# A hybrid attention layer on eight cores: row squares summed through PSUM, a shorter chain to the index scores, weight halves in another order, A scores in 64-row pairs, and a third bank for the last turns

## The edit

- **First stage.** ACT now makes `fhi`, and squares each half of x into PSUM banks 6 and 7; DVE adds them from there into `xacc`; POOL makes `flo`. The steps for the angles (`angles`) stand ahead of all slices on DVE, and their DMA is second in SP's queue. The last two slices of the K weights are loaded into `fraw` and no longer wait for raw buffers.
- **Chain to the index scores.** The index gain is folded into the rotation tables (`cosg`, `sing`, made on POOL) and into the scale of the copies after the turn (`ikcol`); the norm is applied in the doubling. Four ZA rounds and the ckv squares move from ahead of this chain to behind it on ACT, and POOL's ZA low halves wait until `ikdup` is made (`s_ikr`). Relu writes back into its PSUM bank, and DVE reads it there. The ckv norm goes from DVE to ACT, its gain into two later copies.
- **Units.** K 2 is ahead of ZA, K 4 ahead of ZB; index turns and scores stand inside K 1, K 2 and ZA. `clo` moves from POOL to DVE, into the search.
- **A heads.** Queries are no longer padded with zeros: two heads lie in the two 64-row halves of one tile, and `pair_scores` issues the matmuls of both in turn, into different banks. V 5, with the qb turns ahead of its last step, comes after the first pair. Ties 0 to 2 come ahead of `mask(0)`, ties 3 to 6 behind `mask(1)`.
- **B.** Heads 12 to 15 are scored in the first four steps of the B values. From tile 4 on the turns use three banks.

```diff
-ROUNDS = [[i] for i in range(HA)] + [[HA, HA + 1], [HA + 2, HA + 3], [HA + 4, HA + 5], [HA + 6]]
+SCORES_J = {0: 12, 1: 13, 2: 14, 3: 15}
...
+FIRST_PB = USE_AT[("PB", 0, 4)]
+TURN_BANKS = [4 + n % 2 for n in range(FIRST_PB)]
+TURN_BANKS += [(4 + FIRST_PB % 2, 4 + (FIRST_PB + 1) % 2, 1)[(n - FIRST_PB) % 3] for n in range(FIRST_PB, len(USES))]
...
-DUTY_AT = {16: [("kbT", 0), ("kbT", 1)], 22: [("qa",)]}
+DUTY_AT = {9: [("clo",)], 20: [("kbT", 0), ("kbT", 1)], 26: [("qa",)]}
...
-            for k in range(1, KT):
-                pool.wait_ge(s_sq, k + 1)
-                if k >= 2:
-                    pool.wait_ge(s_acc, k - 1)
-                g.tensor_tensor(xacc[:, :], xsq[:, 0, :] if k == 1 else xacc[:, :], xsq[:, k % 2, :], ALU.add)\
-                    .then_inc(s_acc, 1)
+            for k in range(KT):
+                pool.wait_ge(s_fhi, k + 1)
+                g.tensor_tensor(flo[:, k, :], fraw[:, k % NX, :], fhi[:, k, :].bitcast(F32), ALU.subtract)\
+                    .then_inc(s_flo, 1)
...
+            pool.wait_ge(s_ikr, 1)
+            lows(C_ZA)
...
-                a.activation(xsq[:, k % 2, :], xraw[:, k % NX, :], ACT.Square).then_inc(s_sq, 1)
+                for c in range(2):
+                    if k:
+                        act.wait_ge(s_acc, 2 * (k - 1) + c + 1)
+                    a.activation(psum[:, 6 + c, :], xraw[:, k % NX, c * 512:(c + 1) * 512], ACT.Square).then_inc(s_sq, 1)
...
-                if n >= 3:
-                    act.wait_ge(s_isum, n - 2)
                 src = psum[:, 2 * (n // 2 % 2) + n % 2, :]
-                a.activation(relu[:, n % 3, :], src, ACT.Relu).then_inc(s_rel, 1)
+                a.activation(src, src, ACT.Relu).then_inc(s_rel, 1)
...
             unit("K", 0)
-            unit("K", 1)
-            unit("ZA", 0, idx_keys)
-            pe.wait_ge(s_iqr, 1)
-            turn(("iq",), [own_i[:, j * HD:(j + 1) * HD] for j in range(IH)])
-            unit("K", 2, lambda: [idx_scores(n) for n in range(4)])
-            for n in range(4, 2 * IH):
+            unit("K", 1, {6: idx_query})
+            unit("K", 2, {1: idx_keys, 5: lambda: [idx_scores(n) for n in range(4)]})
+            for n in range(4, 6):
                 idx_scores(n)
+            unit("ZA", 0, {2: lambda: [idx_scores(n) for n in range(6, 2 * IH)]})
...
+            def pair_scores(p):
...
+                for cols in (slice(0, 512), slice(512, NKA)):
+                    for n, (q, k) in enumerate(((qahi, khi), (qahi, klo), (qalo, khi))):
+                        for e in range(2):
+                            ins = te.matmul(score_banks(2 * p + e)[:, cols], q[lanes[e], p, :], k[lanes[e], p, cols],
+                                            start=n == 0, stop=n == 2)
...
+            pair_scores(0)
+            unit("V", 5, {3: lambda: key_turn(3), 7: query_turns})
+            p_turn(0)
+            pair_scores(1)
+            p_turn(1)
+            values(0)
...
             for j in range(T):
                 pb_low(0, j)
                 if j == YA_J:
                     y_low(("ya",), 0, 4)
-                if j == LAST_SCORES_J:
-                    mask(HEADS - 1)
+                if j in SCORES_J:
+                    mask(SCORES_J[j])
```

More of the change, by code:

```diff
@@ L532, in w_high @@
             def w_high(n):
-                c, k, raw = stream(n)
-                act.wait_ge(s_w[n % NRAW], 16 * (n // NRAW + 1))
+                c, k, raw, loaded, count = stream(n)
+                act.wait_ge(loaded, count)
                 if k == 0 and c in CHUNK_BEFORE:
@@ L666, in _ @@
             evac("V", 1)
+            act.wait_ge(s_clo, 1)
+            for n in range(2):
+                part_high(("kbT", n), *natural(kbhi, ("kbT", n), n))
             evac("QA", 0)
@@ L978, in scores @@
+                if head % GH == 0:
+                    pe.wait_ge(s_fv, freed(USE_AT[("qb", head // GH)])[1])
+                for cols in (slice(0, 512), slice(512, SEQ)):
+                    te.matmul(dst[:, cols], qbst[:, head, :], kbhi[:, cols], start=True, stop=False)
+                    ins = te.matmul(dst[:, cols], qbst[:, head, :], kblo[:, cols], start=False, stop=True)
                 ins.then_inc(s_sc, 1)
@@ L1057, in uv_product @@
                     pe.wait_ge(s_mk, HEADS)
+                else:
+                    pe.wait_ge(s_fv, freed(max(m for m in range(len(USES) - 1) if TURN_BANKS[m] == B_UV[1]))[1])
                 for n in range(GH):
@@ L1176, in k_low @@
                                 ALU.subtract).then_inc(s_klo, 1)
+            for first in (0, HD):
+                v.memset(ikcol[first:first + ROT, :], 1.0).then_inc(s_one, 1)
+            angles()
             dve.wait_ge(s_cols, 16)
@@ L1180, in _ @@
                 first_split(k)
-                if k == KT // 2:
-                    angles()
-            for k in range(KT):
+                add_square(k)
+            for k in range(KT // 2):
                 k_low(k)
@@ L1191, in _ @@
                 .then_inc(s_ms, 1)
+            for k in range(KT // 2, KT):
+                k_low(k)
             dve.wait_ge(s_rs, 1)
@@ L1354, in _ @@
             mask(1)
-            tie_step(0)
-            tie_step(1)
-            mask(2)
+            for n in range(3, TIE_STEPS):
+                tie_step(n)
             for n in range(2):
```

419 lines of the change are left out of this document (232 added, 187 removed).

## What the kernel has to compute

```python
u = rmsnorm(h, norm_in_gain)                       # (1024, 1024)
qa, ka, va, za, qb, ckv, zb, iq, ik, iw = split_columns(u @ w_in)
# A: 8 heads of 64, causal mixture of three dilated windows, times silu(za), rmsnorm
o_a = dilated_mixture(rope(qa), rope(ka), va)
y_a = rmsnorm(o_a * silu(za), branch_norm_gain_a)
# B: an indexer picks 256 keys per query; 8 heads attend to them over a 128-wide latent
ckv = rmsnorm(ckv, kv_norm_gain); kb = rope(ckv @ w_uk)
iq = rope(iq); ik = rope(rmsnorm(ik, idx_k_norm_gain))
index_score = sum_h relu(iq_h . ik) * iw_h         # 4 heads of 64
sel = top_k(where(causal, index_score, -inf), 256)
o_b = softmax(qb . kb[sel]) @ ckv[sel] @ w_uv
y_b = rmsnorm(o_b * silu(zb), branch_norm_gain_b)
out = rmsnorm(h + concat(y_a, y_b) @ w_out, final_norm_gain)
```

## Where the time went without the edit

| | |
|---|---|
| runs of the kernel | 242.81 us median of 3 (241.45 to 250.79) |
| profiled execution | 240.82 us, of which 238.9 us are the span of its slowest core, core 4 |
| spans of the cores | 235.9 to 238.9 us, granted clock 0.949 to 0.966 |
| PE busy | 202.7 us (85%) |
| DVE busy | 187.0 us (78%) |
| ACT, POOL busy | 132.2 us (55%), 130.8 us (55%) |
| chain that ended last | DVE 46%, PE 27%, issue 9%, DMA 6%, ACT 5%, POOL 4% |

### Profiler output for the unedited kernel

One profiled execution on the slowest core, in us unless ns is written; L12 is line 12 of the kernel. 1 busy time (PEld: TensorE's weight loads), 2 busy tenths in 40 slices (PEclk: granted clock), 3 DMA queues, 4 the chain that ended last, 5 costly groups with the idle time before them and its releaser, 6 DMA issues.

```text
span 238.9 us, 3333 instructions; the slowest of 8 cores (235.9 to 238.9 us)
## 1 busy us (share of the span) xinstructions
PE 202.7 (85%) x1122; PEld 175.6 (73%) x1122; DVE 187.0 (78%) x376; ACT 132.2 (55%) x258; POOL 130.8 (55%) x135
## 2 busy tenths in 40 slices
PE   0696198999549998999999997994999999899990
PEld 0585198899438887998888885882999897688760
DVE  0489999954692599999999999999899887655443
ACT  2579604429905864645624613616768688874332
POOL 2049920309787899899999945421275220079000
PEclk9999769999977999999999999999799999999996
DMA  6996129484361243029770570000044120013002
GB/s 106 257 303 218 42 74 255 158 228 159 99 173 36 90 137 129 0 66 298 211 219 23 153 200 1 1 3 0 1 132 156 66 69 19 3 48 128 3 0 88
DMA packets 13552, 25.99 MB, mean 109 GB/s; under 512 B 2016, under 2 KB 3296, under 8 KB 13536
## 3 DMA queue, kind: packets, MB, share of 16 engines
q1 hardware_dynamic: 13536, 25.79, 36.6%
HBM read 25.26 MB, written 0.52 MB: 108 GB/s over the span
## 4 chain that ended last, share of the span: by engine, by line
DVE 46%; PE 27%; issue 9%; DMA 6%; ACT 5%; POOL 4%; SPq 2%; POOLq 0%; DVEq 0%
DVE hits L1270 16%; PE psum L804 7%; PE psum L809 4%; PE psum L811 4%; PE psum L810 4%; PE psum L997 4%; DMA xraw<-xt 4%; DVE cand L1295 4%; POOL wlo L419 3%; DVE acc L1294 3%; DVE ulo L1161 3%; DVE tlo L1169 3%; DVE mag L1291 3%; DVE flo L1164 2%; DMA wraw<-wkeys 2%
## 5 line engine op out<-in xcount | busy, mean ns | idle before, releaser
L419 POOL TENSOR_TENSOR wlo<-wraw,whi 128x512 fp32r<-128x512 f32 x56 | 76.6, 1403 | 18.3 <-ACT whi L541 17.9
L809 PE MATMUL psum<-whi,uhi 128*128 128x512 f32 (+1 forms) x128 | 51.1, 400 | 2.4 <-ACT ka L615 2.4
L810 PE MATMUL psum<-wlo,uhi 128*128 128x512 f32 (+1 forms) x128 | 50.1, 391 | 0.0
L811 PE MATMUL psum<-whi,ulo 128*128 128x512 f32 (+1 forms) x128 | 49.8, 389 | 0.0
L541 ACT ACTIVATE whi<-wraw 128x512 fp32r<-128x512 f32 (+1 forms) x64 | 37.5, 617 | 13.1 <-DMA wraw<-wkeys 7.6
L1270 DVE TENSOR_SCALAR_CACHE_REDUCE hits<-score,cand 128x1024 uint8<-128x1024 f32 x31 | 39.4, 1270 | 0.0
L809 PEld LDWEIGHTS psum<-whi,uhi 128*128 128x128 f32 x128 | 24.8, 194 | 6.7 <-ACT ka L615 2.8
L811 PEld LDWEIGHTS psum<-whi,ulo 128*128 128x128 f32 x128 | 24.9, 194 | 4.4
L810 PEld LDWEIGHTS psum<-wlo,uhi 128*128 128x128 f32 x128 | 24.8, 194 | 3.8
L809 PE MATMUL psum<-fhi,uhi 128*128 128x256 f32 (+1 forms) x50 | 15.6, 312 | 9.3 <-DVE flo L1164 7.6
L463 POOL TENSOR_TENSOR xacc<-xacc,xsq 128x1024 f32<-128x1024 f32 x6 | 15.1, 2516 | 11.8 <-ACT xsq L583 11.2
(11 more groups left out here) (234 smaller groups left out, 498.5 us busy)
## 6 DMA issues: line engine op xcount, KB each, us to landing
wraw<-wrest SPq DMA_DIRECT2D x56, 256.0 KB, 3.3
xraw<-xt SPq DMA_DIRECT2D x7, 512.0 KB, 8.4
fraw<-wfirst SPq DMA_DIRECT2D x8, 258.0 KB, 6.5
wraw<-wkeys SPq DMA_DIRECT2D x8, 224.0 KB, 7.8
xraw<-xt SPq DMA_DIRECT2D x2, 256.0 KB, 5.7
caus<-caus SPq DMA_DIRECT2D x1, 512.0 KB, 8.7
h<-xrows SPq DMA_DIRECT2D x1, 512.0 KB, 4.2
fgain<-fgain SPq DMA_DIRECT2D x1, 512.0 KB, 4.2
```

Of the source, the lines that this page charges most:

```text
L419: g.tensor_tensor(split_of(c, 1)[:, k, 0:CHUNK_W[c]], raw, hi, ALU.subtract).then_inc(s_wlo, 1)
L809: te.matmul(dst, xh, wh, start=first, stop=False, **kw)
L810: te.matmul(dst, xh, wl, start=False, stop=False, **kw)
L811: return te.matmul(dst, xl, wh, start=False, stop=last, **kw)
```

## Measured

The edit saved 4.6% of the run time.

The changed kernel takes 231.15 us (median of four runs), the kernel before beside it 243.81. The ratio is 0.954, with a 95% interval of 0.947 to 0.961: faster by 4.6%, where 225.0 was forecast from 242.8 (7.3%). The time lies in the range of 215 to 235. The profiled execution took 230.73, its span on the slowest core is 228.6.

A forecast was written before the change was run, and what follows sets the result against it. Bounds: first stage, index-score chain, DVE's search (PE nearly tied), A heads, then a PE-busy tail. Span 238.9 - 10.2 - 21.7 + 1.4 + 6.2 + 7.9 = 222.5 us; plus 1.9 is 224.4, stated as 225; range 215 to 235.

The forecast's parts named there:

- First stage: Start to the end of the sums: 41 us instead of 51.2, at 3.4 us a slice; -10.2 us.
- third rival: The first stage stays bound by loads and its 10.2 us go: time 235 us, chance 0.1.
- Chain to the index scores: End of the sums to the first count of the search: 22.5 us instead of 44.2; -21.7 us.
- Search: DVE's search takes 68.5 us instead of 67.1, with `clo` added and one `qa` subtraction less; +1.4 us.
- A heads: End of the search to the first B turn: 40.5 us instead of 34.3; +6.2 us.
- B values: After the first B turn: ACT and DVE in lockstep, 3.6 us a step, and two weight rounds moved there; +7.9 us.
- Weights or PE bind instead of the search: Late POOL weight chunks delay V and QA units, then the search and pairs: 228 to 234 us, chance 0.2.
- Early gain kept: Mask and exp lockstep hidden, ties covered: give-back 3 us instead of 14, time 213 us, chance 0.1.
- Slower: New idle times keep PE's clock at 1.2 GHz from the A heads to the end: 255 to 270 us, chance 0.04.

The follow-up runs named there:

- after_again: The changed kernel, unedited, measured once more on another chip: 232.6 us, ratio 0.9594 to the kernel before.
- e7_smalladds: The kernel before, with POOL's additions of squares cut from 1024 to 16 columns from the second slice on: 230.1 us, ratio 0.9525.
- e8_again: Second measurement of the changed kernel with `phi` of the next head ahead of the exp, and masks and `qbst` ahead of most ties: 220.9 us, 0.9148.
- e3_ties: The changed kernel with masks 0 and 1 right behind the search, and ties 2 to 6 between later masks: 224.9 us, ratio 0.9249.
- e1_stagger: The changed kernel with ACT's `phi` of the next head issued ahead of the exp, for the first four B heads: 225.8 us, ratio 0.9305.
- e2_relu: The changed kernel with ACT's casts of weight rounds 6 and 7 moved behind relu 3 and relu 7: 230.2 us, ratio 0.9493.
- e6_again: Second measurement of the changed kernel with `phi` ahead of exp, late casts behind relus, and masks and `qbst` ahead of most ties: 218.1 us, 0.9030.

## Review

### Why the prediction was right in sign and too low in time

**First stage, -10.2.** It measured -11.8. DVE and POOL came as worked out, and the pace is PE's row of 3.2 (3.19) in place of the 3.4 taken. ACT needs less, 2.98, and is done with slice 7 at 32.5, nearly 5 us before the sums start. In `after_again` PE's granted clock was 0.81 from 25 to 40: its slices were 3.60 apart and the sums came 2.5 later, though ACT's pace was again 2.98. `e7_smalladds` shows that POOL's additions in SBUF made the old first stage long. The Trainium skill, "SBUF — State Buffer", section Who interferes with whom, says that DVE and GpSimd take turns at a shared pair of SBUF ports, and that a DVE instruction with at most one SBUF input, outside its two-port modes, doesn't contend. The trace agrees on both sides: `ulo`, two SBUF inputs, took 1.08 beside `flo` and 0.75 alone, and the additions from PSUM took 0.64 each beside it. The third rival (stage not shortened, 235) is out.

**Chain to the index scores, -21.7.** This is the term that missed, -17.6, and it missed on one core. I had allowed relu 0 about 1 us of lateness behind ACT's rounds 6 and 7, and on core 5 it was nearly 4. Round 7's raw buffer is freed by POOL's second low half after 48.49; its transfer is issued at 51.0 and arrives at 57.28, 6.2 later, while the first score product starts at 53.30. On core 0 of the same execution the transfers issued from 49.8 to 53.6 took 2.7 to 3.2, relu 0 started at 54.83 instead of 57.82, PE didn't idle, and the first count came 22.6 behind the sums, the forecast's 22.5. The 1.0 that core 5 lost beyond those 3.0 falls where PE, after its wait of 2.24, ran at a clock of 0.50 (59.3 to 62.5; core 0 had 1.00 throughout). Seven of eight cores were at 22.6 to 23.9, all eight of `after_again` at 22.6 to 23.1, and with the two casts moved all eight are at 22.6. So the prediction named the wait and priced it right for most cores; it put no price on a slow transfer behind POOL's two chunks, and the time is that of the slowest core. `e8_again` has such a core too. Why the transfer is slow on one core, no run shows.

**Search, +1.4.** +1.7.

**A heads, +6.2.** +6.6, but two misses cancel in it, which is luck. `mask(0)` is 5.6 instead of 4.6 behind the search: `rank` took 3.27, not 2.28, beside POOL's `klo`. With ties 3 to 6 at 6.0 instead of 5 the first `p_turn` is 14.2 behind the search and not 12.1. From there to the first B turn it took 26.7 and not 28.4. The other seven cores have 40.9 to 43.1 for the whole against 40.5 forecast. `e3_ties` shows that the order of the ties is worth 4.2 of the 6.6 on this core; the rest is not split here. The pair counted at 1.3 measured 1.25. The Trainium skill, "TensorEngine Tiling (Array Packing)", section Tiling Modes, says that tiles of different rows work in parallel and that a change of mode drains the engine: the first half the trace bears out (1.25 against 2.19). Of the drain it shows little: two products of 256 columns follow the two before them in 0.11 (136.08 to 136.19), and the first product at full rows follows in 0.22 (to 136.41), so that a change costs about 0.1 here.

**B values, +7.9.** +10.8 (52.9 against 42.1). The lockstep is there, 3.63 a step against 3.6 forecast, and `e1_stagger` removes it. `phi(4)` is 16.2 behind the turn and not 14.6, since `phi(0)` starts 1.2 behind the turn and the first step takes 4.06. From `phi(4)` to the end it took 36.7 and not 35.4. There `zb` takes 1.47 beside POOL's chunks, but no run isolates that. The third bank was put at 0 to -1; undone, it costs 0.8 to 2.9 us of this stretch, depending on the core, part of it the clock's.

**The sum.** The forecast span was 222.5, the measured 228.6. The 6.1 between them are +4.1 in the chain, +2.9 in the B values, +0.7 in search and A heads, and -1.6 in the first stage. The missed 4.1 alone would not have shown in the time: with them taken out and nothing else (`e2_relu`), the time fell by at most 1 us. The other seven cores show it too: their first counts are 2.7 to 4.3 earlier than core 5's, their first B turns only 0.7 to 2.7. So the working, term by term and added up, also missed that this term depends on the A heads: whatever comes early waits for the ties, and PE's clock falls while it does (0.50 against 0.86 in 141 to 146). The bounds named for the range add up to 219 to 236, not 232, which changes nothing in it.

**Rivals.** *Weights or PE bind instead of the search* (228 to 234) gives the right time by another way. PE was not late in the first run; on the chip with a clock of 0.88 it was, by 3.7, under cover of the ties. *Early gain kept* (213) needs all three edits, and the kernel with them reached 218.1. *Slower* by a lasting low clock did not come: 1.00 in 206 to 216. Its price of 45 us comes from no row; 60 us of work at half speed would add 60.

What stays open is why the A heads and the tail still take 2 to 4 us more than before in `e6_again` (36.7 against 34.3, 38.2 against 34.1).

### What to carry to other kernels

An early gain is worth what the order behind it lets through: take each gain to the next fixed order of every engine before adding it up, and test the late stages first. Compare the same stretch on all cores before a wait is called the kernel's: one core's slow transfer can set the time. Work put "where there's room" on an in-order queue (ties, casts fed by a transfer, an exp that needs its own engine's last result) is priced by what stands behind it, not by its own time. Ask of every move which two engines now wait for each other once a step.
